# Keeping the gates of the first eight expert tiles on chip, and making the masks once per layer

### What is the reference?

```python
def peer_ffn(x, wq, keys, u, v):
    ...
    s1, i1 = lax.top_k(sc[:, :, 0], PEER_TOPK)
    s2, i2 = lax.top_k(sc[:, :, 1], PEER_TOPK)
    ...
    eidx = jnp.take_along_axis(cidx, pos, axis=-1)
    gate = jax.nn.softmax(top, axis=-1)
    ...
        act = jax.nn.gelu(jnp.einsum('td,tkd->tk', xb, u[ib]))
        return jnp.einsum('tk,tkd->td', gb * act, v[ib])
```

### What does the change do?

The gates of the first eight expert tiles (slice 0) are copied by ScalarE from the four buffers into a tile of their own, `peer_first` (8 KB a partition), and are neither stored nor loaded; the stores take the other 15 slices. VectorE gates tiles 0 to 7 from `peer_first`. SyncE waits for the stores and asks for slices 1 and 2 at the third dense tile, where slices 0 and 1 were asked for ahead of the first. To make room, the masks `upper`, `strict`, `lower`, `same`, `reset` and the weights `lru_w` and `lora` move into the memory that the mixers hold; GpSimd makes the masks in each layer beside the input projection, and no longer at the start of the program.

```diff
@@ -98,22 +98,7 @@
             def keep(out, src, pattern, base, mult, op=ALU.is_ge, fill=0.0):
                 step(nc.gpsimd.affine_select(out=out, in_=src, compare_op=op, fill=fill, base=base,
                                              pattern=pattern, channel_multiplier=mult))
-            one = k.ones[:, :]
-
-            keep(k.ident[:, :], one, [[-1, P]], 0, 1, ALU.is_equal)
-
-            keep(k.upper[:, :], one, [[1, P]], 0, -1)
-            keep(k.strict[:, :], one, [[1, P]], -1, -1)
-            keep(k.lower[:, :], one, [[-1, P]], -1, 1)
-
-            for b in (8, 16, 32, 64):
-                m = k.same[b][:, :].rearrange("p (n w) -> p n w", w=b)
-                o = one.rearrange("p (n w) -> p n w", w=b)
-                keep(m, o, [[-b, P // b], [0, b]], 0, 1)
-                keep(m, m, [[b, P // b], [0, b]], b - 1, -1)
-            step(nc.gpsimd.memset(k.reset[:, :], 1.0))
-
-            step(nc.gpsimd.memset(k.reset[:, :].rearrange("p (c w) -> p c w", w=32)[:, :, 0:1], 0.0))
+            keep(k.ident[:, :], k.ones[:, :], [[-1, P]], 0, 1, ALU.is_equal)
             step(nc.gpsimd.iota(k.iota16[:, :], pattern=[[1, 16]], base=0, channel_multiplier=0,
                                 allow_small_or_imprecise_dtypes=True))
             step(nc.gpsimd.iota(k.iota128[:, :], pattern=[[1, P]], base=0, channel_multiplier=0,
@@ -259,6 +244,11 @@
                 at = it * per + u
                 at = slice(at, at + 1) if isinstance(it, int) else bass.ds(at, 1)
                 return out[:, at, lead:lead + SEQ].rearrange("p a t -> p (a t)")
+
+            if beside:
+                @block.gpsimd
+                def _(pool):
+                    beside.masks(pool, s)
 
             @block.scalar
             def _(act):
@@ -598,7 +588,7 @@
 
 
 
-    signals = ("lru_dve_done", "x_ready", "gates_sum", "lam_abs", "lam_exp", "sigmoids", "rate_ready", "a_ready",
+    signals = ("masks_done", "lru_dve_done", "x_ready", "gates_sum", "lam_abs", "lam_exp", "sigmoids", "rate_ready", "a_ready",
                "tanhs", "u_sq", "root", "gelu_done", "conv_done", "silu_done",
                "small_turned", "dt_abs", "dt_exp", "a_exp")
     CONV_AFTER = (9, 12, 13, 15)
@@ -616,6 +606,25 @@
         self.th, self.den, self.gel, self.scan = (k.xT[:, 2 * n:2 * n + 2, :] for n in range(4))
         self.x_pad = sb("lru_x_pad", [P, 2, 2, SEQ])
         self.lam, self.l1, self.l2, self.l3, self.l4 = (sb(f"lru_{n}", [P, 2]) for n in ("lam", "l1", "l2", "l3", "l4"))
+
+    def masks(self, pool, s):
+        nc, k = self.nc, self.k
+        step = in_order(pool, s["masks_done"])
+
+        def keep(out, src, pattern, base, mult):
+            step(nc.gpsimd.affine_select(out=out, in_=src, compare_op=ALU.is_ge, fill=0.0, base=base,
+                                         pattern=pattern, channel_multiplier=mult))
+        one = k.ones[:, :]
+        keep(k.upper[:, :], one, [[1, P]], 0, -1)
+        keep(k.strict[:, :], one, [[1, P]], -1, -1)
+        keep(k.lower[:, :], one, [[-1, P]], -1, 1)
+        for b in (8, 16, 32, 64):
+            m = k.same[b][:, :].rearrange("p (n w) -> p n w", w=b)
+            o = one.rearrange("p (n w) -> p n w", w=b)
+            keep(m, o, [[-b, P // b], [0, b]], 0, 1)
+            keep(m, m, [[b, P // b], [0, b]], b - 1, -1)
+        step(nc.gpsimd.memset(k.reset[:, :], 1.0))
+        step(nc.gpsimd.memset(k.reset[:, :].rearrange("p (c w) -> p c w", w=32)[:, :, 0:1], 0.0))
 
     def gate_products(self, pe, s):
         nc, k = self.nc, self.k
@@ -1628,6 +1637,7 @@
 GROUPS = DENSE // GROUP
 READ = 8
 STAGES = 4
+GATES_LOAD_AT = 2
 
 
 CHOOSE_AT = {2: 0, 3: 12, 1: 82}
@@ -1872,7 +1882,7 @@
 
 
 
-    with stage(nc, "dve_done", "shifted", "exps", "indexed", "chosen", "turned", "kept", "hot1", "hot2", "hot1_act", "spread", "copied",
+    with stage(nc, "dve_done", "shifted", "exps", "indexed", "chosen", "turned", "kept", "hot1", "hot2", "hot1_act", "spread", "copied", "first_in",
                "stored0", "stored1", "stored2", "stored3", "u_done", "gelus_u", "gated", "v_done", "dots", "gelus", "early_gelus", "early_coefs", "diagonals", "coefs", "summed", "early_in", "late_in", "y_added",
                "g_in0", "g_in1", *[f"u_in{n}" for n in range(U_RING)], *[f"v_in{n}" for n in range(V_RING)]) as (block, s):
         row_in = k.row_in
@@ -1918,10 +1928,11 @@
                     sp.wait_ge(s["v_done"], j - V_RING + 1)
                 else:
                     sp.wait_ge(stored[2 + j // 2], 16 * (GROUPS // STAGES))
+                    sp.wait_ge(s["first_in"], GROUPS - STAGES + 1 + j // 2)
                 sp.dma_start(k.ring[:, j % V_RING, :], A["peer_uv"][bass.ds((l * TILES + j) * P, P), DM:2 * DM]).then_inc(v_in[j % V_RING], 16)
 
             def load_gates(c):
-                if c >= 2:
+                if c >= 3:
                     sp.wait_ge(s["gated"], READ * (c - 1))
                 sp.dma_start(near[:, c % 2, :, :, :].rearrange("p g j t -> p (g j t)"),
                              p.gates[:, c:c + 1, :, :].rearrange("p a g n -> p (a g n)")).then_inc(g_in[c % 2], 16)
@@ -1929,11 +1940,14 @@
                 load_u(j)
             for j in range(V_RING):
                 load_v(j)
-            for n in range(STAGES):
-                sp.wait_ge(stored[n], 16 * (GROUPS // STAGES))
-            load_gates(0)
             for j in range(TILES):
-                if j % READ == 0 and j // READ + 1 < TILES // READ:
+                if j == GATES_LOAD_AT:
+                    for n in range(STAGES):
+                        sp.wait_ge(stored[n], 16 * (GROUPS // STAGES))
+                    sp.wait_ge(s["first_in"], GROUPS)
+                    load_gates(1)
+                    load_gates(2)
+                if j % READ == 0 and 3 <= j // READ + 1 < TILES // READ:
                     load_gates(j // READ + 1)
                 if RUN_AHEAD + U_RING - 1 + j < TILES:
                     load_u(RUN_AHEAD + U_RING - 1 + j)
@@ -2102,8 +2116,9 @@
                                k.bank[2 + q % 2][:, :].rearrange("p (j t) -> p j t", t=4)).then_inc(s["copied"], 1)
                 if q % 4 == 3:
                     act.wait_ge(s["copied"], q + 1)
-                    act.dma_start(p.gates[:, :, g:g + 1, :].rearrange("p c a n -> p c (a n)"),
-                                  spread_of(g).rearrange("p (c j) t -> p c (j t)", j=READ)).then_inc(stored[stage_of(g)], 16)
+                    act.dma_start(p.gates[:, 1:TILES // READ, g:g + 1, :].rearrange("p c a n -> p c (a n)"),
+                                  spread_of(g)[:, READ:TILES, :].rearrange("p (c j) t -> p c (j t)", j=READ)).then_inc(stored[stage_of(g)], 16)
+                    nc.scalar.copy(p.first[:, :, GROUP * g:GROUP * (g + 1)], spread_of(g)[:, 0:READ, :]).then_inc(s["first_in"], 1)
             exps(0)
             for beat in range(BEATS):
                 for t in KEEP_AT:
@@ -2179,9 +2194,14 @@
             def gate_tile(j):
                 dve.wait_ge(s["gelus_u"], j + 1)
                 c = j // READ
-                dve.wait_ge(g_in[c % 2], 16 * (c // 2 + 1))
                 mine = act_of(j).rearrange("p (g t) -> p g t", t=GROUP)
-                nc.vector.tensor_tensor(mine, mine, near[:, c % 2, :, j % READ, :], ALU.mult).then_inc(s["gated"], 1)
+                if c == 0:
+                    dve.wait_ge(s["first_in"], GROUPS)
+                    gate = p.first[:, j, :].rearrange("p (g t) -> p g t", t=GROUP)
+                else:
+                    dve.wait_ge(g_in[c % 2], 16 * ((c + 1) // 2))
+                    gate = near[:, c % 2, :, j % READ, :]
+                nc.vector.tensor_tensor(mine, mine, gate, ALU.mult).then_inc(s["gated"], 1)
             for _ in choose_chunk(nc, k, p, s, dve, mark, settle, 0):
                 pass
             choosing = {t: choose_chunk(nc, k, p, s, dve, mark, settle, t) for t in CHOOSE_AT}
@@ -2261,6 +2281,7 @@
         p.hot2 = sb("peer_hot2", [P, HOTS, P])
         p.diagonal = sb("peer_diagonal", [P, DIAGONALS, P])
         p.staging = sb("peer_staging", [P, 2 * P * GROUP])
+        p.first = sb("peer_first", [P, READ, DENSE])
         p.acts_u = sb("peer_acts_u", [P, OWN_ACTS * DENSE])
         p.slots = sb("peer_slots", [P, ROW_SLOTS, 2 * DM])
         experts(nc, k, p, A, l)
@@ -2315,15 +2336,8 @@
         k.smallT = sb("smallT", [P, TT, 16])
         k.dt = sb("dt", [P, TT * SSD_HEADS])
         k.da = sb("da", [P, TT * SSD_HEADS])
-        k.lru_w = sb("lru_w", [P, 2, 2, 64])
-        k.lora = sb("lora", [P, 512])
         k.ident = sb("ident", [P, P])
         k.ones = sb("ones", [P, P])
-        k.upper = sb("upper", [P, P])
-        k.strict = sb("strict", [P, P])
-        k.lower = sb("lower", [P, P])
-        k.same = {b: sb(f"same{b}", [P, P]) for b in (8, 16, 32, 64)}
-        k.reset = sb("reset", [P, SEQ])
         k.iota16 = sb("iota16", [P, 16])
         k.iota128 = sb("iota128", [P, P])
         k.first_row = sb("first_row", [P, 1])
@@ -2336,6 +2350,11 @@
```

(5 more changed lines are left out.)

### What did one profiled run look like?

How to read it: one execution, slowest core, us unless ns; L and a number is a source line. 1 busy time by engine, 2 the same in 40 slices (tenths; PEclk the granted TensorE clock), 3 DMA queues, 4 the chain that set the end, 5 groups by cost and what they waited for, 6 DMA issues and landing times. The chain is left out here.

```text
span 3634.1 us, 40345 instructions
## 1 busy us (share of the span) xinstructions
PE 3180.5 (88%) x13476; PEld 2220.9 (61%) x13476; DVE 2378.4 (65%) x5204; ACT 791.2 (22%) x1998; POOL 886.4 (24%) x864
## 2 busy tenths in 40 slices
PE   7967879698799999999688788787887999999996
PEld 6746668565466666666276566676555666666652
DVE  4666438987776666666647654489777666666665
ACT  2433322166000000000024333212660000000000
POOL 0013113156222222222200231131562222222222
PEclk9979789799899999999999887898998999999998
DMA  3101021589999999999731011215999999999996
GB/s 115 52 1 51 24 82 53 178 302 387 356 417 417 416 417 416 416 416 402 276 105 35 1 51 36 81 55 189 326 373 355 417 417 416 417 416 415 416 401 268
DMA packets 235344, 943.34 MB, mean 260 GB/s; under 512 B 19584, under 2 KB 85632, under 8 KB 164864
## 3 DMA queue, kind: packets, MB, share of 16 engines
q0 software_dynamic: 73728, 536.90, 36.3%
q1 hardware_dynamic: 95360, 370.31, 27.0%
q10 hardware_dynamic: 66048, 33.56, 3.1%
HBM read 904.52 MB, written 35.65 MB: 259 GB/s over the span
## 5 line engine op out<-in xcount | busy, mean ns | idle before, releaser
L2009 PE MATMUL bank<-peer_x_late,xT 128*128 128x256 f32 x4096 | 939.7, 384 | 91.8 <-ACT peer_acts_u L2085 49.0
L2009 PEld LDWEIGHTS bank<-peer_x_late,xT 128*128 128x128 f32 x4096 | 787.0, 193 | 304.1 <-issue 148.7
L2147 DVE CUSTOM_DVE_ANT_0 peer_slots<-peer_slots,wide 128x1024 f32<-128x1024 f32 x512 | 628.5, 1228 | 512.1 <-DMA peer_slots<-in_peer_uv,peer_rows 509.7
L1951 POOL DMA_INDIRECT peer_slots<-in_peer_uv,peer_rows x512 | 523.3, 1022 | 1457.3 <-DVE h L2164 1320.0
L2029 PE MATMUL bank<-ring,peer_acts_u 128*128 128x512 f32 x1280 | 587.8, 604 | 61.6 <-DVE peer_acts_u L2184 61.3
L2164 DVE SCALAR_TENSOR_TENSOR h<-peer_slots,peer_coef,h 128x1024 f32<-128x1024 f32 x404 | 518.1, 1282 | 7.2
L2029 PEld LDWEIGHTS bank<-ring,peer_acts_u 128*128 128x128 f32 x1280 | 245.8, 193 | 321.9 <-issue 309.4
L2029 PE MATMUL bank<-ring,wide 128*128 128x512 f32 x768 | 344.5, 593 | 2.7 <-DMA ring<-in_peer_uv 2.5
L2029 PEld LDWEIGHTS bank<-ring,wide 128*128 128x128 f32 x768 | 145.2, 190 | 154.7 <-issue 141.8
L2139 DVE TENSOR_TENSOR peer_hot<-iota,peer_picks 128x512 f32<-128x512 f32 x256 | 167.8, 701 | 54.5 <-PE bank L1998 43.4
L2085 ACT ACTIVATE peer_acts_u<-bank 128x256 f32<-128x256 f32 x160 | 60.4, 381 | 655.8 <-PE bank L2009 655.7
(11 more groups left out here) (465 smaller groups left out, 4013.3 us busy)
## 6 DMA issues: line engine op xcount, KB each, us to landing
xT<-in_peer_ut SPq DMA_DIRECT2D x256, 512.0 KB, 16.8
ring<-in_peer_uv SPq DMA_DIRECT2D x256, 512.0 KB, 16.3
peer_staging<-gates SPq DMA_DIRECT2D x32, 1024.0 KB, 18.8
ring<-in_w_in SPq DMA_DIRECT2D x48, 512.0 KB, 3.7
ring<-in_peer_wq SPq DMA_DIRECT2D x32, 512.0 KB, 3.6
gates<-ring ACTq DMA_DIRECT2D x16, 1024.0 KB, 16.7
gates<-peer_staging ACTq DMA_DIRECT2D x16, 1024.0 KB, 22.5
nsa_w<-in_cmp_w SPq DMA_DIRECT2D x2, 4096.0 KB, 12.2
```

What stands on the lines that cost most here:

```text
L1951: nc.gpsimd.indirect_dma_start(out=p.slots[:, n % ROW_SLOTS, :], out_offset=None, in_=A["peer_uv"], in_offset=bass.IndirectOffsetOnAxis(ap ...
L2009: last = nc.tensor.matmul(k.bank[bank_of[j]][:, 0:DENSE], u_raw[:, j % U_RING, b * P:(b + 1) * P], p.x_late[:, b, :], start=b == 0, stop=b ...
L2147: nc.vector.tensor_tensor_reduce(out=u, in0=u, in1=k.wide[:, t, :], scale=1.0, scalar=0.0, op0=ALU.mult, op1=ALU.add, accum_out=p.dots[:, ...
```

### What were the times without the change?

| what | value |
|---|---|
| time, median of 3 runs (range) | 3635.28 us (3634.43 to 3640.79) |
| the profiled execution, its span | 3634.1 us |
| TensorE / VectorE / ScalarE / GpSimd busy | 88% / 65% / 22% / 24% of the span |
| HBM read / written | 904.52 MB / 35.65 MB |
| gates stored: ScalarE's queue, 32 DMAs of 1024 KB | 16.7 us (from `ring`) and 22.5 us (from `peer_staging`), issue to landing |
| gates loaded: SyncE's queue, 32 DMAs of 1024 KB | 18.8 us, issue to landing |
| first stage: GpSimd's constants end; work of the next stage begins | 7.19 us; 9.43 us |

### Did it help?

The edit saved 0.93% of the run time.

The changed kernel takes 3602.08 us (median of 4 runs, 3599.65 to 3605.16), the kernel before 3635.39 us in the same comparison. The ratio is 0.9907, 95% interval 0.9891 to 0.9923: 33 us less. That is inside the range of the prediction and 3 us under its point.

A forecast was written before the change was run, and what follows sets the result against it. The prediction took DMA, full at 417 GB/s, as the limit of the expert stage except at the turn. Two layers give 2 x (6 + 9) = 30 us less: 3605 us, range 3588 to 3623.

The forecast's parts named there:

- term for the turn: Turn from building gates to dense tiles: three DMA stretches lack 13 us of full DMA; 9 us a layer come back.
- discount of 4 us a layer for VectorE: At the turn: VectorE, busy 19.55 and 19.18 of 20 us, lets only 9 of 13 us come back.
- term for the bytes: Gate stores and loads where DMA is full: 3.5 us less storing and 2.5 us less loading, 6 us a layer.
- The masks: Mask making moved to where GpSimd is idle: costs or saves 2 us at most.
- small ScalarE copies of the gates: Sixteen small copies on ScalarE should hide behind other work.
- way to a slower kernel: Third tile: SyncE, held for the last store, starves weight rings; VectorE overloaded; some 10 us more, 3645 us; slower 0.06.
- DMA alone is the limit of the dense part: From about 780 us to each layer's expert stage end, DMA limits, full at 417 GB/s while TensorE is busy too.

### Why was the prediction right?

**The main cause.** Ahead of the dense tiles, the kernel before sent the last gates to memory and read the first slice back before TensorE could go on: a store that took 25.0 us to land, with a load end to end behind it, while TensorE stood 20.9 us in layer 1 and 20.5 us in layer 2. With the gates of tiles 0 to 7 on chip, that wait fell to 8.2 and 9.9 us, 23 us less in both layers together. Putting back that wait alone, with the saved bytes left out, brought the time from 3602 to 3624.8 us; taking away the wait alone, with all bytes moved, gave 3615.2 us where the kernel before took 3633.7. The total gain is 33 us of 3635 (ratio 0.9907); the smaller part of it comes from the 4.2 MB that are no longer moved.

The Trainium skill ("DMA: Bandwidth & Descriptors", section "Two DMAs through the same engine are not ordered") says that a transfer that reads what another wrote has to wait for the first one's completion semaphore, whichever queue it is on. The kernel before does so, and its trace shows the price: SyncE asked for the load at 934.47 us, when the store that ScalarE had issued at 909.42 had landed after 25.0 us.

**The term for the turn was right in kind, and by the rows somewhat low.** The turn is the time from the last quad to the first dense `v` tile and the refill behind it. The prediction counted the DMA's missing GB/s around the old wait, 13 us of full DMA a layer, and let 9 of them come back, 18 us in all. From 880 to 1000 us of layer 1 the six 20 us stretches of the kernel before lacked 337 GB/s together against 417 (381, 395, 346, 281, 353, 409), those of the kernel after 117 (349, 416, 378, 409, 417, 416). The difference of 220 GB/s over 20 us is 4.4 MB, 10.5 us. In layer 2, six stretches placed alike around the turn (from 2690 us before and from 2664 us after) lacked 361 and 148 GB/s, 10.2 us. That is 21 us in all. The discount of 4 us a layer for VectorE was thus larger than the 2.5 to 2.8 us that did not come back: VectorE was still busy 19.02 and 19.55 us of 20 in two stretches after, and the DMA share in them was 1.02 and 1.00 (378 and 409 GB/s), where it had been 0.74 and 0.93 in the two stretches of the kernel before in which VectorE was as busy (19.55 and 19.18). The runs can't tell 18 from 21: taking away the wait was worth 17 us (11 to 23) with all bytes moved and 23 us with the bytes left out, where the wait put back was 3 to 5 us a layer longer than the old one. Nor do they tell this way of pricing from a simpler one, by which the turn became 12.8 and 10.5 us shorter, because VectorE's waits of 14.8 and 14.3 us for the gates are gone: that gives 23 us.

**The term for the bytes was right within what can be measured.** It said 12 us: 3.5 us a layer for 1.05 MB less to store, from the store queue's own share, and 2.5 us for 1.05 MB less to load at 417 GB/s. Without the bytes but with the old wait the kernel was 10 us faster than before (4 to 16); with the bytes but without the wait it was 13 us slower than the kernel after (17 by the ratios to the kernel before). The 12 us lie in that spread, which is too wide to confirm the price of either part. The traces place the gain where the stores are: the quads took 181.1 and 185.5 us before and 177.8 and 174.9 after, 13.9 us less together, where the stores' part of the term was 7 us; but the length of the quads varies by as much between traces with the same stores (185.5 and 175.7 us). A gain of the load alone is not seen in them.

**The masks were rightly left out of the sum.** The mask move alone took 3636.1 us against 3633.7 (ratio 1.0005, 0.999 to 1.002). In the kernel after, GpSimd is done with the constants at 2.06 us where it was at 7.19, but the next stage begins at 10.03 us where it began at 9.43. It begins 0.8 us after the input has landed in both: the input is asked for at 0.81 us and took 8.4 us to land, where it took 7.8. The small ScalarE copies of the gates hid too, as the prediction said: even the last one, 12.8 us late, was done before VectorE came to it.

**The way to a slower kernel was real in its cause and harmless in its effect.** The prediction's strongest way to slower was that SyncE, waiting at the third tile for the last store, starves the rings of weights. SyncE is indeed held there: the last store is issued at 907.00 us and takes 27.7 us to land, and the next slices are asked for at 934.73. But its issue before that was at 931.12, so it was held for some 3 us. The `u` and `v` tiles for that time were in the rings already, and TensorE was busy 20.00 of 20 us in each stretch from 940 to 1000 us.

**What sets the rest of the wait.** TensorE still stands 8 to 10 us at each turn, and VectorE comes last there, not ScalarE's late copy. The copy into `peer_first` ends at 920.1 us in layer 1, held up by the store issue ahead of it on ScalarE. VectorE comes to the first gate at 924.31 and does not wait for the copy:

```profile
924.31 1.14 DVE L2204 TENSOR_TENSOR peer_acts_u<-peer_acts_u,peer_first 128x256 f32<-128x256 f32 x3
```

In the kernel before it came there at about the same time and then waited 14.75 us, the time in brackets:

```profile
939.43 1.10 DVE L2184 TENSOR_TENSOR peer_acts_u<-peer_acts_u,peer_staging 128x256 f32<-128x256 f32 x3 [14.75 <-DMA peer_staging<-gates]
```

Between 906.5 and 924.3 us VectorE goes through dot products in its fixed order and waits 7.8 us for their gathers. In layer 2 of the kernel after the copy ends at 2705.9 and VectorE comes at 2711.78; with all bytes moved and the wait gone, the copy ended at 916.4 and VectorE came at 931.53. So by these traces an earlier copy would bring nothing. Whether an earlier place of the first gate in VectorE's order would wasn't tried.

**What stays open.** How much of the quads' length from run to run is chance: over the five kernels' traces they took 174.9 to 177.8 us in the four layers with fewer bytes, and 181.0 to 186.7 us in five of the six layers with all bytes, but 175.7 us in the sixth. And that DMA alone is the limit of the dense part, as the prediction had it, is not shown: from 1000 to 1100 us DMA is full at 417 GB/s and TensorE is busy in all of the 100 us, before and after, and that part kept its length.

### What carries over to other kernels?

A buffer that goes out to memory and comes back costs more than its bytes when the first reader waits for the last writer: the store and the load lie end to end, and here the store alone, at 346 to 395 GB/s of DMA traffic, took 25 us. Keep on chip only the part that is read first, enough to cover the round trip of the rest (here 1 of 16 slices covers eight of 128 tiles that take 848 us, so 53 us), and ask for the rest behind the first work. Where the DMA is full, price such a bubble by the GB/s that are missing around the wait, and price the bytes apart from it. Here 21 us, read from the rows of both kernels, and the 12 us forecast for the bytes add up to the 33 us measured; that they meet so closely is luck in part, as the wait was worth 17 to 23 us and the bytes 10 to 17 us in the runs that had only one of them.

### What did the runs show of the hardware that was not expected?

Issuing a store can hold ScalarE for many microseconds. The same instruction takes 0.37 us for one store and 12.77 us for the next, the last of layer 1, which comes 8 us behind it. These are rows of ScalarE's timeline of the kernel after (start, duration, engine and line, what, idle time before it):

```profile
899.04 0.37 ACTq L2119 DMA_DIRECT2D gates<-peer_staging  x1
...
907.00 12.77 ACTq L2119 DMA_DIRECT2D gates<-peer_staging  x1
919.81 0.30 ACT L2121 COPY peer_first<-peer_staging 128x128 f32<-128x128 f32 x1 [12.84 <-issue]
```

All that stands behind the issue in ScalarE's program waits with it, the copy of 0.30 us here. It was so with the last store in the kernel before too (11.85 us at 909.42 and 11.71 us at 2719.29) and in the kernel with the wait put back (15.57 us at 904.71). It is not so with every last store: with all bytes moved and the wait gone it took 0.52 us, 16.9 us behind the store before it; with the masks alone moved it took 0.57 us in layer 1, 11.8 us behind, and 17.86 us in layer 2, 8.9 us behind. A short distance alone does not do it: in the kernel with the wait put back the store at 844.53 us, 8.8 us behind the one before it, took 0.37 us. What decides stays open. The Trainium skill ("DMA: Bandwidth & Descriptors", section "Issuing engines are not separate DMA queues") calls the time to initiate a DMA usually small relative to the DMA itself; that holds for the store at 899.04 and not for the one at 907.00, whose issue is nearly half of its 27.7 us.
